# Order of weight splits, pairs of blocks and modulation rows behind the norms of a two-part transformer kernel

**Profile.** The page is one execution under the profiler, slowest core; times in us unless marked ns, Lnnn a source line. Parts: engine busy times, 40 slices in busy tenths (PEclk is TensorE's granted clock), DMA queues, the critical chain, the costliest instruction groups (busy, mean ns, idle before and its releaser), DMA issues.

```text
span 3183.1 us, 45582 instructions
## 1 busy us (share of the span) xinstructions
PE 2990.6 (94%) x19670; PEld 2465.7 (77%) x19670; DVE 1575.1 (49%) x2204; ACT 1223.0 (38%) x1750; POOL 304.3 (10%) x288
## 2 busy tenths in 40 slices
PE   8999888897999999999989999999999999897899
PEld 7998878896864777887656788876777888784799
DVE  4467756554456333334874333346643333536454
ACT  3245564445334322224344222344542223425443
POOL 1000001102000111112001001100010111000111
PEclk9999999998999999999999999999999999998999
DMA  7836314454311354223104432241035422221353
GB/s 280 311 116 238 120 67 167 152 186 160 132 53 36 137 185 146 96 101 147 68 28 184 172 132 94 101 154 40 1 146 185 154 98 93 94 80 40 115 179 131
DMA packets 59608, 407.64 MB, mean 128 GB/s; under 512 B 6504, under 2 KB 9832, under 8 KB 11024
## 3 DMA queue, kind: packets, MB, share of 16 engines
q1 hardware_dynamic: 58368, 401.02, 34.7%
q0 software_dynamic: 1040, 3.71, 0.4%
HBM read 403.62 MB, written 1.09 MB: 127 GB/s over the span
## 4 chain that ended last, share of the span: by engine, by line
PE 84%; DVE 8%; ACT 5%; issue 2%; POOL 0%; DMA 0%; DVEq 0%; ACTq 0%; POOLq 0%
PE bank L505 25%; PE bank L506 23%; PE bank L507 23%; DVE wlo L1779 3%; PE bank L602 3%; ACT whi L1156 2%; PE bank L611 1%; PE bank L930 1%; PE bank L980 1%; PE bank L924 1%; PE bank L1064 1%; PE bank L934 1%; DVE small L2464 1%; PE bank L1052 1%; DVE pt L2481 1%
## 5 line engine op out<-in xcount | busy, mean ns | idle before, releaser
L1779 DVE TENSOR_TENSOR wlo<-raw,whi 128x2048 fp32r<-128x2048 f32 x282 | 646.4, 2292 | 429.1 <-ACT whi L1156 428.5
L1156 ACT CAST whi<-raw 128x2048 fp32r<-128x2048 f32 x282 | 536.4, 1902 | 594.0 <-PE bank L507 593.9
L505 PE MATMUL bank<-xnhi,whi 128*128 128x512 f32 (+1 forms) x1776 | 674.0, 380 | 46.1 <-DVE wlo L1779 20.6
L506 PE MATMUL bank<-xnlo,whi 128*128 128x512 f32 (+1 forms) x1776 | 658.5, 371 | 0.0
L507 PE MATMUL bank<-xnhi,wlo 128*128 128x512 f32 (+1 forms) x1776 | 657.3, 370 | 0.0
L505 PEld LDWEIGHTS bank<-xnhi,whi 128*128 128x128 f32 x1776 | 342.7, 193 | 147.5 <-issue 65.0
L507 PEld LDWEIGHTS bank<-xnhi,wlo 128*128 128x128 f32 x1776 | 342.8, 193 | 56.5
L506 PEld LDWEIGHTS bank<-xnlo,whi 128*128 128x128 f32 x1776 | 343.3, 193 | 51.7 <-issue 0.2
L505 PE MATMUL bank<-hidhi,whi 128*128 128x512 f32 (+1 forms) x1024 | 373.5, 365 | 0.2 <-DVE wlo L1779 0.2
L506 PE MATMUL bank<-hidlo,whi 128*128 128x512 f32 (+1 forms) x1024 | 371.6, 363 | 0.0
L507 PE MATMUL bank<-hidhi,wlo 128*128 128x512 f32 (+1 forms) x1024 | 371.3, 363 | 0.0
(11 more groups left out here) (317 smaller groups left out, 4243.9 us busy)
## 6 DMA issues: line engine op xcount, KB each, us to landing
raw<-in_wall SPq DMA_DIRECT2D x378, 1024.0 KB, 4.8
x<-in_x SPq DMA_DIRECT2D x2, 1024.0 KB, 7.3
bias<-relative_offsets POOLq DMA_DIRECT2D x2, 768.0 KB, 7.4
x<-relative_offsets POOLq DMA_DIRECT2D x2, 768.0 KB, 10.3
out<-x SPq DMA_DIRECT2D x1, 1024.0 KB, 4.8
vec<-in_vec SPq DMA_DIRECT2D x1, 665.0 KB, 9.8
cst<-in_cst SPq DMA_DIRECT2D x1, 465.0 KB, 10.9
rope<-in_rope POOLq DMA_DIRECT2D x1, 320.0 KB, 3.2
```

Of the source, the lines that this page charges most:

```text
L505: mm(out, wh, xh, start=first, stop=False)
L506: mm(out, wh, xl, start=False, stop=False)
L1156: nc.scalar.copy(b.whi[u % SPL][:], b.raw[pos % RAW][:]).then_inc(*R.made("hi_ready"))
L1779: ttn(b.wlo[u % SPL][:], b.raw[blocks[u] % RAW][:], b.whi[u % SPL][:], ALU.subtract).then_inc(*R.made("lo_ready"))
```

**Starting point.**

- time, median of 3 runs: 3184.18 us (3180.7 to 3185.09)
- profiled execution: 3184.91 us, span 3183.1 us
- TensorE busy: 2990.6 us (94%), 19670 matmuls
- VectorE busy: 1575.1 us (49%)
- ScalarE busy: 1223.0 us (38%)
- GpSimd busy: 304.3 us (10%)
- mean granted clock: 0.971
- high halves of weights, line 1156: 282, 1902 ns each
- low halves of weights, line 1779: 282, 2292 ns each

**Computes.**

```python
# first part
h = h + hybrid_mixer(rmsnorm(h, norm1_w), ...)
h = h + swiglu(rmsnorm(h, norm2_w), w_ffn_in, w_ffn_out)
x = rmsnorm(h, final_norm_w)

# second part, for i in range(4); streams l (latent) and c (context), each with its modulation
mod = silu(c) @ w_mod[i] + b_mod[i]                  # sh1, sc1, gt1, sh2, sc2, gt2
h = rms_norm(x, g_norm_mix[i]) * (1.0 + sc1) + sh1
x = x + gt1 * mixer(h)                               # 0, 3: gated linear attention; 1: conv; 2: attention
h = rms_norm(x, g_norm_mlp[i]) * (1.0 + sc2) + sh2
x = x + gt2 * (square(relu(h @ w_mlp_in[i])) @ w_mlp_out[i])
# in the last layer the context stream ends behind its keys and values
```

**Patch.**

- A pair stands only behind norms of 512 tokens. Behind the first part's second norm and the last layer's MLP norm (256 tokens) the two blocks are multiplied one after the other, the first of them column by column as the columns come; the second block is copied and split after the columns.
- Behind a norm of 512 tokens VectorE makes the second block's low half after it has scaled three columns and made the first column's low half, and makes each later low half of a column two columns behind the scaling, no longer one.
- VectorE takes the modulation rows at the start, before columns 1 and 5 and three at the end (before: at the start, before columns 1, 2 and 5 and two at the end). TensorE multiplies the fourth modulation block one column later.
- In the pair, the last four columns (before: three) are finished accumulator by accumulator.
- Behind a pair, ScalarE copies the third block (`whi`) before it takes the first block's products, no longer after; VectorE's low half of it still comes after.
- In the convolution layer GpSimd builds the tap weights only when the columns' low halves are done.

```diff
+def paired(i, which):
+    return i < LAYERS - 1 or which == 0
...
-    def first_units(x, tokens, kc=KC, tail=3, single=False):
+    def first_units(x, tokens, kc=KC, tail=4, single=False):
...
     norm_sum(S)
-    for _ in first_units(b.xn1, (S, S)):
-        pass
     for p, n in enumerate((8, 8, 6)):
-        stage(n if p else n - 2, b.xn1, S)
+        stage(n, b.xn1, S, fresh=(p == 0))
...
         if i == LAYERS - 1:
             norm_sum(t)
+            if which:
+                return
...
         for k in first_units(b.xn, tokens, **kw):
-            if k in (1, 3, 4):
+            if k in (2, 3, 4):
                 block()
...
-            stage(4, b.xn, t, ahead=0 if p else 2)
+            stage(4, b.xn, t, fresh=(p == 0), ahead=2 if paired(i, 1) and p == 0 else 0)
...
# ScalarE; VectorE's stage is as before
-    def stage(n, body=None, last=False, ahead=False):
+    def stage(n, body=None, last=False, ahead=False, skip=-1):
         for k in range(n):
-            if not (last and k == n - 1) and not (ahead and k == 0):
+            if not (last and k == n - 1) and not (ahead and k == (1 if n > 1 else -1)) and k != skip:
                 split()
...
-    rstd(S, D)
+    rstd(S, D, ahead=False)
...
-        stage(n, ffn, ahead=(p == 0))
+        stage(n, ffn)
...
-        stage(4, beside_qk)
+        stage(4, beside_qk, skip=0)
...
-        rstd(t, D)
+        rstd(t, D, ahead=paired(i, 1))
...
-            stage(4, hidden, ahead=(p == 0))
+            stage(4, hidden, ahead=(p == 0 and paired(i, 1)))
...
# GpSimd, convolution layer
+            pool.wait_ge(R.sems["part_lo"], g["part"])
...
# VectorE, norm_mod (norm2 of the first part and its stage lose their split and "ahead" as well)
-        split()
+        pairs = paired(i, which)
...
-            if ahead and c in (1, 2, 5):
+            if ahead and c in (1, 5):
                 take_rows(bank[5])
             ttn(part(t), b.x[:, c, 0:t], b.rstd[:, 0:t], ALU.mult).then_inc(*R.made("part_ready"))
-            if c:
-                second_half(c - 1)
+            if pairs and c == 2:
+                second_half(0)
+                split()
+            if c >= 3 if pairs else c:
+                second_half(c - 2 if pairs else c - 1)
+        if pairs:
+            second_half(KC - 2)
         second_half(KC - 1)
         if ahead:
-            take_rows(bank[5])
-            take_rows(bank[5])
+            for _ in range(3):
+                take_rows(bank[5])
```

More of the change, by code:

```diff
@@ L1395, in splits_and_functions @@
     tables()
-    rstd(S, D)
+    rstd(S, D, ahead=False)
     for c in range(KC):
         part(b.xn1[0][:, c, :], width=S)
-    for p, n in enumerate((8, 8, 6)):
+    for n in (8, 8, 6):
         def ffn(k):
@@ L2129, in vectors @@
     stage(4, add_to_x)
-    split()
     norm1("norm2")
-    for fp, n in enumerate((8, 8, 6)):
+    for n in (8, 8, 6):
         def ffn(k):
@@ L2140, in ffn @@
             ttn(p, bank_of(1)[:, 0:S], b.sg[1][:, 0:S], ALU.mult).then_inc(*R.made("chunk_taken"))
-        stage(n, ffn, ahead=(fp == 0))
+        stage(n, ffn)
         stage(4, add_to_x)
```

**Estimate beforehand.** TensorE, busy 94% of the span, was taken to bound the kernel. Gains of 6.3 us (512-token norms), 3.5 and 1.5 us (256-token norms) and 1 us (earlier copy) made about 12 us, hence 3172 us, range 3161 to 3180.

**Effect.** The edit hardly moved the run time (-0.45%).

The changed kernel takes 3169.85 us (median of 6 runs, 3167.08 to 3175.78) against 3184.22 us before (6 runs, 3180.7 to 3187.09): a ratio of 0.9955, 95% interval 0.9942 to 0.9968, or 14.4 us less. The profiled execution took 3170.17 us with a span of 3168.4 us. TensorE's busy time hardly moves (2995.9 us after 2990.6), and neither does its mean granted clock, the share of its full clock that TensorE was given (0.970 after 0.971); the number of instructions differs by two.

What follows compares the result with a forecast made beforehand.

Steps and rivals of the forecast that it cites:

- The 256-token norms: At the two unpaired norms, first column and third block's low half come sooner: 3.5 us, and 1.5 at the last layer.
- The third block's earlier copy: Behind pairs without modulation blocks beside them, ScalarE's copy before the first block's products can tell: 1 us.
- the 0.59 us wait: Third block's wait at the first layer's MLP norm, behind a modulation row delivered only after the pair: left standing.
- The late low half at the 512-token norms: Second block's low half, moved behind the third scaled column, leaves the path: 0.9 us at each of seven norms, 6.3 us.
- the first link: At the seven norms of 512 tokens, the first products come about 0.9 us sooner.
- six matmuls at half clock: In the first column at 512-token norms: TensorE needs the second block's low half only after six half-clock matmuls.
- The modulation rows: Taking them last frees VectorE of a wait in mid-norm that TensorE hardly felt: given nothing.
- The other side: At each norm, longer half clock and a low half delaying the second block eat the gain: 3186 us; chance slower 0.08.

**Why the prediction was right, and where it was wrong.**

The forecast was 3172 us, in a range of 3161 to 3180 us, and the kernel took 3169.85 us. The total was right; two of its terms were wrong by about 6 us each in opposite directions, and cancelled. That the sum came so close is in good part luck.

**The main cause.** The gain comes from shorter waits of TensorE for split weight blocks and first columns, at the two norms of 256 tokens and at the third block behind the pairs (two weight blocks multiplied together). With only those parts of the change (256-token norms unpaired, third block copied first, four-column tail) the kernel took 3170.94 us against 3187.02 us, a ratio of 0.9950 (0.9936 to 0.9963), where the whole change gave 0.9955 (0.9942 to 0.9968).

**The 256-token norms: right.** The prediction gave 3.5 us to the first part's norm and 1.5 us to the last layer's, for a first column that starts sooner and a third block that is split sooner. Unpaired alone, the two gave 5.6 us (ratio 0.9982, 0.9973 to 0.9991). The third block's waits of 3.03 and 3.41 us vanished and the first product's fell from 6.35 to 3.07 us and from 4.97 to 3.09 us. In the whole change the third block's low half at the first part's norm started 5.4 us sooner (572.51 after 577.95), where the prediction said 3 to 4. The waits fell by 11.6 us, of which half arrived. At the last layer's norm the granted clock of the 20 us from the first product fell from 0.84 to 0.78, 1.2 us of work at full clock; the rest of the difference is open, and no run shows how the 5.6 us divide between the two norms.

**The third block's earlier copy: the mechanism was named, the size was wrong.** The prediction gave 1 us to ScalarE's earlier copy of the third block, at the pairs without modulation blocks beside them. The copy alone gave 3.8 us (ratio 0.9988, 0.9979 to 0.9997); with the four-column tail, which the sum left out, it gave 7.3 us (0.9977, 0.9968 to 0.9985). The prediction had read the third block at one MLP norm, where a modulation row that comes after the pair holds the low half and the 0.59 us wait indeed stayed. Where no modulation row follows, behind the convolution's inner norm and at the gated linear attention's output products, the wait was 2.47 and 3.08 us, and it fell to nothing and to 1.71 us. The prediction named such pairs but read the wait at none of them.

**The late low half at the 512-token norms: the first link held at most of them, the sum did not.** VectorE now makes the second block's low half behind the third scaled column. The prediction said that the first products would come 0.9 us sooner at each of seven norms, and that this was 6.3 us of time. They do come sooner: from the start of the exponential of `rstd` to the first product it was 5.06 us before and 4.10 us after at the first layer's MLP norm, and over all seven the sum of these intervals, read in the same way, fell by 8.4 us. But with only the late low half and the new order of the modulation rows added to the kernel before, the time fell by 3.8 us (ratio 0.9988, 0.9979 to 0.9997), and in the whole change the two bring nothing that can be measured: without them the kernel is as fast (0.9950 against 0.9955).

Part of the 8.4 us is not theirs. At the convolution layer's mixer norm the interval fell from 6.94 to 4.11 us, but only to 5.05 us with the late low half and the rows alone. GpSimd seems to have a part there: before, VectorE's first scaling ran while GpSimd built the tap weights and took 1.96 us; in the changed kernel, where GpSimd builds them from 1479.72 on, it took 0.69 us (kernel before, GpSimd and VectorE; then kernel after, VectorE):

```profile
1463.49 11.48 POOL L1727 TENSOR_TENSOR tapw<-cst,vec 128x512 f32<-128x512 f32 x8
1471.66 1.96 DVE L2172 TENSOR_TENSOR part<-x,rstd 128x512 f32<-128x512 f32 x1
```

```profile
1464.55 0.69 DVE L2180 TENSOR_TENSOR part<-x,rstd 128x512 f32<-128x512 f32 x1 [2.29 <-ACT rstd L1233]
```

In the traces the rest is taken back above all at one place, the first layer's mixer norm. In the kernel before, the second block's low half ended there only 0.25 us behind `rstd`, so that the first product gained no more than 0.1 us (4.24 and 4.12 us after the exponential). The pair's first block has one group of 128 features there and not two, so TensorE comes to the second block after three matmuls, and the late low half is not ready (timeline of TensorE, kernel after):

```profile
785.76 0.47 PE L512 MATMUL bank<-xnhi,whi 128*128 128x512 f32 x1 [0.77 <-DVE xnlo L2174]
787.76 0.80 PE L512 MATMUL bank<-xnhi,whi 128*128 128x512 f32 x1 [0.82 <-DVE wlo L1788]
```

The prediction counted six matmuls at half clock as cover; at this norm, and at the last layer's mixer norm, where the wait is 0.39 us, there are three. Behind the convolution layer's mixer norm there are six, but the clock there is 1.00, and a wait of 0.38 us is left. The stretch from this norm to the next is longer with the late low half in all three pairs of traces: 3.2 and 3.3 us with it added to the kernel before (old and new rows), 5.0 us in the changed kernel against the same without it. The other six stretches together are 5.0 us shorter with the new rows, and 3.7 us shorter in the changed kernel. (A stretch runs from the exponential of `rstd` at one norm to that at the next; the one behind the convolution's inner norm is left out; the clocks are granted clocks of the 20 us from the first product; one trace of each kernel.)

| kernel | clock behind the first layer's mixer norm | clocks behind all seven norms, summed | stretch from the first layer's mixer norm, us | the other six stretches, us |
|---|---|---|---|---|
| before | 0.91 | 6.34 | 297.38 | 1837.97 |
| before, with the late low half | 0.85 | 6.19 | 300.58 | 1841.19 |
| before, with the late low half and the new rows | 0.83 | 6.40 | 300.67 | 1832.93 |
| changed, without the late low half and the new rows | 1.00 | 6.57 | 292.76 | 1837.56 |
| changed | 0.83 | 6.15 | 297.76 | 1833.88 |

These are single traces, and a kernel with the late low half at the other six norms alone was not run.

The granted clock has a part in it. At the first layer's mixer norm it is 0.83 to 0.85 in the three kernels with the late low half, and 0.91 to 1.00 in the others. Over all seven norms the changed kernel's clocks sum to 6.15, and to 6.57 without the late low half and the rows: over stretches of 20 us that is 8.4 us of full-clock work, against 7.3 us by which the first products come sooner between these two kernels. At the fourth norm, where both kernels come to the first product at 1691.55, this is how the 20 us behind it look, in the changed kernel and then without the late low half and the rows (columns: stretch, its length, busy time and count of TensorE, weight loads, VectorE, ScalarE and GpSimd, then granted clock, DMA share, GB/s):

```profile
1691.55:1711.55 20.00, 20.00 (x103) 15.48 (x103) 10.59 (x16) 10.44 (x20) 0.00 (x0) 0.85 0.77 289
```

```profile
1691.55:1711.55 20.00, 20.00 (x123) 15.33 (x124) 9.82 (x17) 10.54 (x20) 0.00 (x0) 0.95 0.70 281
```

But that a sooner first product costs clock is not a rule that the traces bear out. With the late low half and the new rows alone the seven clocks sum to 6.40, no less than the 6.34 before, although the first products come 7.2 us sooner; and 6.57 is the highest sum of all kernels, those without the late low half reaching from 6.31 up. No run held the clock fixed, so how much of the gain the clock took stays open.

**The modulation rows: wrong.** The prediction gave the rows nothing, since TensorE hardly felt VectorE's wait in mid-norm. With the old order of VectorE the rows alone were not moved in any run, so whether that held there is not shown. With the late low half and the old rows the kernel took 3193.87 us, 6.7 us more than before; with the rows moved it took 3181.6 us. At the first layer's MLP norm a row ahead of the third column held VectorE 1.13 us and with it the first low half, and TensorE waited 1.94 us for it. The rows' order is what the late low half needs in order not to lose.

**The other side.** The prediction's way to a slower kernel was a longer stretch at half clock and a delayed second block, 3186 us. Both happened at the first layer's mixer norm, where the second block waited 0.82 us and the clock was 0.83; the stretch behind it is 5.0 us longer than without the late low half and the rows, which outweighs the 3.7 us by which the other six are shorter. Elsewhere neither shows as a rule, and the kernel stayed 14.4 us faster than before.

On the clock, the Trainium skill's page "TensorE: Matmul & The Clock Gate", section "What's actually happening", says that the default state is throttled and that activity releases it. This case's traces agree: behind the wait at the first layer's mixer norm, slices of 2 us of the changed kernel show a granted clock of 0.50 (787.76 to 791.76) and, with TensorE busy throughout, 1.00 from 793.76 on, which are the two levels of 1.2 and 2.4 GHz. But a start about 1 us sooner did not bring the clock back as much sooner in the whole change: the seven stretches from the first product average 0.88 in the changed kernel and 0.94 without the late low half and the rows.

**What to carry to other kernels.**

Before a wait is priced, read the same step at every place where the code runs it: the third block's wait was 0.59 us at one norm and 2.47 us at another, and the sum by the first of them missed most of what that step gave. The same holds for what covers a delay: six matmuls covered the late low half behind four of five norms, and three behind neither of two. A start that comes sooner behind an idle TensorE is not yet time won; compare the stretch behind it, its length and its granted clock, in more than two kernels. When work is moved on an engine that also waits for the consumer (here the modulation rows on VectorE), look at what stands ahead of it in the new order: the late low half made the kernel 6.7 us slower with the rows in their old places and 3.8 us faster with the rows moved.

**What was not expected of the hardware.**

The mean granted clock of a whole program hides what happens at its norms: it is 0.970 in the changed kernel's trace and 0.973 without the late low half and the rows, at the same time within the interval, but behind single norms the 20 us from the first product range from 0.83 to 1.00. The other runs without the late low half and the rows have 0.971 and 0.972, so that one trace lies at their upper end. Stages in which no instruction was changed moved too. With the 256-token norms unpaired alone, the stretch from the second layer's mixer norm to the convolution's inner norm took 172.10 us and not 169.80 (from the exponentials of `rstd` at 1462.92 and 1635.02; 1469.88 and 1639.68 before). From the first `rstd` to the first part's second norm, which no edit of the late low half or the rows touches, the trace with both took 549.01 us and the trace before 545.21. So a difference of a few us in one stage of one trace is no proof of a cause, and the parts were judged by the runs' ratios. What decides at which of such places the clock is back sooner was not isolated. VectorE's scaling took 1.96 us beside GpSimd's tap weights and 0.69 us without them, which the prediction's sum left out.
